# Three blocks of each head's gate projection, ScalarE's sigmoid and two u turns, placed behind the triangular products

### What is the reference?

```python
def sb_block(q, k, v, q_pos, k_pos):
    z = jnp.einsum('bqhd,bkhd->bhqk', q, k, preferred_element_type=jnp.float32) * (SB_HEAD_DIM ** -0.5)
    mask = (k_pos[None, :] < q_pos[:, None])[None, None]
    log_keep = jnp.where(mask, jax.nn.log_sigmoid(-z), 0.0)
    log_after = lax.cumsum(log_keep, axis=3, reverse=True) - log_keep
    w = jnp.where(mask, jnp.exp(jax.nn.log_sigmoid(z) + log_after), 0.0)
    return jnp.einsum('bhqk,bkhd->bqhd', w.astype(v.dtype), v)
...
    proj = xn @ w_in
    q, k, v, p_rw, gate_sb, gate_rw = jnp.split(proj, IN_SPLITS, axis=-1)
...
    mixed = (jax.nn.sigmoid(gate_sb) * (o_sb.reshape(B, T, SB_WIDTH) @ w_branch_sb)
             + jax.nn.sigmoid(gate_rw) * (o_rw @ w_branch_rw))
```

### What was edited?

On TensorE 13 of the 16 gate blocks stay where they were, and three run after the triangular products. On ScalarE the sigmoid, the store of the gate and the high split of the next head's K weights come behind the copy of V's last rows and the three exponentials. On VectorE turn 6 comes behind the `SPL` chain, ahead of turn 7, which was there already.

```diff
                 mm.then_inc(S["vt_ready"], 1)
-                project(3)
+                pe.wait_ge(S["at_acc_free"], UNITS * i + 3 + 1)
+                gate = unit_product(pe, W, 3, acc[1], xh, xl, UNITS, i)
+                for _ in range(KB - 3):
+                    next(gate)
                 pe.wait_ge(S["vtm_evac"], 2 * i + 1)
                 pe.transpose(psR[0:DEC, 1, 0:P], VT[:, SEQ:T], cst["ident"][:, :]).then_inc(S["vt_ready"], 1)
...
                 tri(lambda b: z_at(0, b * P), (0, 1, 2, 3), cols).then_inc(S["tri_ready"], 1)
+                for mm in gate:
+                    pass
+                mm.then_inc(W.used, 2)
...
                 act.activation(NA[:, :], NA[:, :], ACT.Ln, bias=1.0).then_inc(S["act_sp"], 1)

+                act.wait_ge(S["vt_ready"], 2 * i + 2)
+                act.activation(VTM[0:DEC, 4, :], psR[0:DEC, 1, 0:P], ACT.Copy).then_inc(S["vtm_evac"], 1)
+                for n, b in enumerate("ABC"):
+                    act.wait_ge(S["tri_ready"], 3 * i + n + 1)
+                    act.activation(WT[:, zcols[b]], zbank[b], ACT.Exp).then_inc(S["wt_exp"], 1)
                 W.wait_used(act, 3, UNITS, i)
                 act.wait_ge(S["gate_stored"], 16 * i + 16)
                 act.activation(GB[:, :].rearrange("p (h t) -> p h t", h=2), acc[1][:, :, 0:H2],
                                ACT.Sigmoid).then_inc(S["at_acc_free"], 1)
                 act.wait_ge(S["at_acc_free"], UNITS * i + 6)
                 act.dma_start(gates_d[bass.ds(i, 1)].rearrange("a p n -> (a p) n"), GB[:, :]).then_inc(S["gate_stored"], 16)
                 W.split_hi(act, 5, UNITS, i)
-                act.wait_ge(S["vt_ready"], 2 * i + 2)
-                act.activation(VTM[0:DEC, 4, :], psR[0:DEC, 1, 0:P], ACT.Copy).then_inc(S["vtm_evac"], 1)
-                for n, b in enumerate("ABC"):
-                    act.wait_ge(S["tri_ready"], 3 * i + n + 1)
-                    act.activation(WT[:, zcols[b]], zbank[b], ACT.Exp).then_inc(S["wt_exp"], 1)
...
-                for c in range(TURNS - 1):
+                for c in range(TURNS - 2):
                     R.turn(dve, c, i)
                 dve.wait_ge(S["act_sp"], 2 * i + 2)
...
                 ch.end()
-                R.turn(dve, TURNS - 1, i)
+                for c in range(TURNS - 2, TURNS):
+                    R.turn(dve, c, i)
```

### What does the profiler show before the change?

One profiled execution on the slowest core, in us unless ns is written; L12 is line 12 of the kernel. 1 busy time (PEld: TensorE's weight loads), 2 busy tenths in 40 slices (PEclk: granted clock), 3 DMA queues, 4 the chain that ended last, 5 costly groups with the idle time before them and its releaser, 6 DMA issues. The chain is left out here.

```text
span 4964.2 us, 90896 instructions
## 1 busy us (share of the span) xinstructions
PE 4705.5 (95%) x35388; PEld 4529.8 (91%) x35388; DVE 2917.7 (59%) x4666; ACT 1411.4 (28%) x1816; POOL 2253.0 (45%) x878
## 2 busy tenths in 40 slices
PE   6999889999999799969999989999999999999998
PEld 5999888888989798969998989999999999999997
DVE  4333245555554433338778946647777777777775
ACT  3323322222222221122333333322333323323322
POOL 2222222212221133334442245547777777777773
PEclk8999999999999999989999999989999999999999
DMA  6999833333333277943234465548788888887883
GB/s 225 337 343 333 313 111 131 122 129 131 121 123 123 73 239 255 338 161 110 103 117 157 188 231 156 162 156 304 288 304 296 293 303 290 297 302 287 304 297 124
DMA packets 343105, 1077.01 MB, mean 217 GB/s; under 512 B 99328, under 2 KB 152960, under 8 KB 263808
## 3 DMA queue, kind: packets, MB, share of 16 engines
q1 hardware_dynamic: 291120, 782.96, 45.7%
q0 software_dynamic: 36864, 268.45, 14.5%
q10 hardware_dynamic: 14928, 22.84, 1.2%
HBM read 876.84 MB, written 197.29 MB: 216 GB/s over the span
## 5 line engine op out<-in xcount | busy, mean ns | idle before, releaser
L154 POOL TENSOR_TENSOR wlo<-raw,whi 128x2048 fp32r<-128x2048 f32 x170 | 785.9, 4623 | 2037.6 <-ACT whi L150 1778.5
L168 POOL TENSOR_TENSOR wlo<-raw,whi 128x1024 fp32r<-128x1024 f32 x432 | 1042.8, 2414 | 505.4 <-ACT whi L164 502.4
L164 ACT ACTIVATE whi<-raw 128x1024 fp32r<-128x1024 f32 x432 | 458.0, 1060 | 1042.8 <-PE psS L236 409.9
L236 PE MATMUL accs<-xh,whi 128*128 128x272 f32 x2624 | 575.1, 300 | 77.4 <-DMA at_before<-in_cst 40.5
L2151 DVE SCALAR_TENSOR_TENSOR Y<-R,HD,Y 128x2048 f32<-128x2048 f32 x127 | 461.3, 3632 | 218.6 <-DMA R<-in_v,IDX 213.1
L236 PE MATMUL accs<-xh,wlo 128*128 128x272 f32 x2624 | 544.8, 289 | 0.0
L236 PE MATMUL accs<-xl,whi 128*128 128x272 f32 x2624 | 544.1, 289 | 0.0
L236 PEld LDWEIGHTS accs<-xh,whi 128*128 128x128 f32 x2624 | 414.0, 189 | 101.4 <-issue 58.1
L236 PE MATMUL psS<-hh,wlo 128*128 128x416 f32 x1408 | 497.5, 353 | 0.0
L236 PE MATMUL psS<-hh,whi 128*128 128x416 f32 x1408 | 493.9, 351 | 0.0
L236 PE MATMUL psS<-hl,whi 128*128 128x416 f32 x1408 | 492.0, 349 | 0.0
(11 more groups left out here) (397 smaller groups left out, 9703.2 us busy)
## 6 DMA issues: line engine op xcount, KB each, us to landing
raw<-in_u SPq DMA_DIRECT2D x128, 1024.0 KB, 5.0
raw<-in_v SPq DMA_DIRECT2D x128, 1024.0 KB, 5.8
raw<-in_w_in SPq DMA_DIRECT2D x82, 1024.0 KB, 8.1
at_UI<-in_u SPq DMA_DIRECT2D x64, 1024.0 KB, 9.0
u_d<-at_UO SPq DMA_DIRECT2D x256, 256.0 KB, 6.2
g_d<-STG SPq DMA_DIRECT2D x8, 3328.0 KB, 10.3
Ge<-g_d SPq DMA_DIRECT2D x64, 416.0 KB, 8.4
wo_UI<-in_u SPq DMA_DIRECT2D x24, 1024.0 KB, 9.1
```

The source lines that it names most:

```text
L154: pool.tensor_tensor(self.lo[:, c % 2, :], self.raw[:, c % 2, :], self.hi[:, c % 2, :].bitcast(F32), ALU.subtract).then_inc(self.split_don ...
L164: act.activation(self.half(self.hi, c, h), self.half(self.raw, c, h), ACT.Copy).then_inc(self.hi_done, 1)
L168: pool.tensor_tensor(self.half(self.lo, c, h), self.half(self.raw, c, h), self.half(self.hi, c, h).bitcast(F32), ALU.subtract).then_inc(se ...
L236: mm = pe.matmul(out, w(k), x(k, n), start=a, stop=z)
```

### What were the times without the change?

| | |
|---|---|
| time before, median of 3 runs | 4964.0 us (4960.96 to 4967.25) |
| the profiled execution: its time, its span | 4965.98 us, 4964.2 us |
| PE / PEld busy share of the span | 95% / 91% |
| DVE / ACT / POOL busy share | 59% / 28% / 45% |
| DMA moved, mean over the span | 1077.01 MB, 217 GB/s |

### What did the forecast say?

TensorE was taken to set the pace in the attention heads; filling its wait gave 8 heads x 2.16 us = 17 us off, less a little, so 4948 us, range 4938 to 4963.

### What happened to the run time?

The edit hardly moved the run time (-0.4%).

The kernel with the change takes 4945.88 us (median of 6 runs, 4941.63 to 4947.4) against 4965.84 us before, measured beside it: 0.996 times, interval 0.995 to 0.9971, 20 us less. The profiled execution has a span of 4945.6 us against 4964.2 us; TensorE is busy for 4702.4 us of it in place of 4705.5 us.

A forecast was written before the change was run, and what follows sets the result against it.

The forecast's parts named there:

- The three gate blocks fill TensorE's wait ahead of the product with V: In each attention head, three gate blocks (2.23 us) fill TensorE's 2.16 us wait, 17 us off in 8 heads.
- SPL is complete in time if the u turn goes behind it: Ahead of the triangular products: SPL complete some 1.5 us earlier, near 384.8; thirteenth gate block ends near 385.4; no new wait.
- The transfers fit: DMA side: store and load issued about 3.5 us later; a head 2.2 us shorter asks for about 354 GB/s, just fitting.
- The way to the slower side that was named: Later store delays weights; TensorE waits ahead of the triangular products; 1.5 us a head net, 4976 us; chance of slower 0.09.
- The late weight split costs nothing: Sigmoid, its table load and one weight split come later, but the next product needing them is about 12 us away.

### Why was the prediction right in the time and wrong in the account?

The time fell by 20 us, and 4945.88 us lies in the range that was given (4938 to 4963). The steps, one by one:

- **The three gate blocks fill TensorE's wait ahead of the product with V, 2.16 us a head, 17 us in all: right for the wait, wrong for what brings the time.** The three blocks take 2.34 us, and the wait went from 17.6 us to 0 in eight heads. But ScalarE's new order alone (the copy of V's last rows and the three exponentials ahead of the sigmoid and the weight split), with every gate block ahead of the triangular products as before, already took 15.8 us off, and the whole change on the same chip 18.9 us. The change with all its gate blocks put back ahead of the triangular products still took 16.5 us off. This is the step that failed: the gain was put down to the blocks, and ScalarE's part of the change was counted only as something that does no harm.
- **The main cause is ScalarE's new order, which brings most of the gain without any block being moved.** It frees VectorE's masks from GpSimd's split, and with the shorter wait TensorE keeps its clock. In the kernel before, GpSimd's split of the next K weights ran beside VectorE's masks, the last step ahead of the product with V, in six of eight heads, so the masks took 1.40 us or more in place of 0.93 us and TensorE waited 2.21 us or more in place of 1.74 us. The new order of ScalarE puts that split behind the masks. Putting GpSimd's split alone behind the masks took 13.2 us off, with nothing else changed. Of the 15.8 us of ScalarE's order, 3.7 us are this wait itself and 1.9 us a wait in the first head for SPL, the input of the triangular products; about 10 us are the clock, which the prediction left out: TensorE's busy time in the triangular products and the product with V was 111.3 us in place of 121.6 us. Before, four of the six heads whose masks ran beside the split fell to 1.2 GHz in the product with V, right behind the wait; the two heads with the short wait had fallen in the triangular products, ahead of it. With ScalarE's order none of the eight did. That the clock goes with the length of this wait is shown by adding a write of VectorE ahead of the masks to ScalarE's order alone, which made the wait 0.39 us longer with the split still clear of the masks: six heads fell in the product with V, the busy time was 124.8 us, and the time was 4970.2 us against 4967.24 us before. In all ten profiled executions together, the clock fell in the product with V behind 11 of 15 waits of 2.08 us or more, and in none of the other 65 heads, with waits of 1.75 us or less. Why four of the 15 kept the clock stays open; a longer wait also shifts all that follows it, and that was not varied by itself.
- **Where the blocks' share went.** Over ScalarE's order the blocks and the u turn behind SPL take away another 13.9 us of waiting and yet bring only about 3 us (with one block behind in place of three, the gain was already 18.7 us). In the change five of eight heads fall to low clock late in the triangular products, four of them without any wait ahead: busy time 119.5 us against 111.3 us. That gives back 8 us of it, and 1.8 to 2.8 us of waiting for SPL another part. Before against after hides this, since one loss of clock stands in place of another: the busy time was 121.6 us before and 119.5 us after, so that the wait of 17.6 us looks like nearly the whole gain. The blocks without ScalarE's new order were not measured. The quickest head that kept the clock took 63.78 us in the change, 65.10 us with ScalarE's order alone and 65.57 us before; in the change, one that lost it took 64.80 us or more. What makes the heads from the fourth on fall, and not the first three, was not found.
- **SPL is complete in time if the u turn goes behind it: right, with small waits in some heads.** It was complete 0.7 us ahead of the triangular products in one head after (372.41 and 373.09 us), and all waits for it are 1.8 us in eight heads. With the turn put back ahead of it and all else as changed they were 7.2 us, and the gain was 16.7 us.
- **The transfers fit: right.** The sync queue's wait for the product with V shrank from 29.2 us in five heads to 12.0 us in four but did not vanish, and a head of the change ran at 354 GB/s. (The prediction put the DMA engines at 97% to 98%; the head at 355 GB/s showed 99%.) The way to the slower side that was named, late weights that hold up SPL, did not grow: in eight heads ScalarE waited 10.6 us for weights against 13.4 us before, and TensorE 1.8 us for SPL against 1.9 us.
- **The late weight split costs nothing: right inside the heads, not at their end.** After the last head GpSimd's split now ends last, 0.3 us ahead of the next phase's first load, which starts 6.1 us after TensorE's last product in place of 3.3 us, 2.8 us more, once. Before and after (timeline):

```profile
602.86 0.40 PE L559 MATMUL psS<-WT,VTM 32*128 32x32 f32 x2
...
606.58 0.35 SPq L728 DMA_DIRECT2D rw_ident<-in_cst  x1
```

```profile
582.18 0.40 PE L565 MATMUL psS<-WT,VTM 32*128 32x32 f32 x2
...
583.85 4.50 POOL L154 TENSOR_TENSOR wlo<-raw,whi 128x2048 fp32r<-128x2048 f32 x1 [22.31 <-ACT whi L150]
...
588.66 0.35 SPq L735 DMA_DIRECT2D rw_ident<-in_cst  x1
```

So the forecast time held by luck, because two errors offset each other: a gain of the clock and of shorter masks was not seen, and the blocks brought far less than the wait that they filled. Two of the rows that the prediction used gave a sign of it: the wait was 1.74 us in the head that it read, and not the mean of 2.16 us, and a whole head had a mean granted clock of 0.97.

The Trainium skill (GPSIMD Engine Reference, section Specifications) says that GpSimd shares SBUF interfaces with VectorE and names VectorE instructions with two SBUF inputs as a case of contention. The masks have two such inputs, and the trace agrees: the largest of them took 877 ns in the mean of eight heads before, six of them with the split beside it, and 425 ns clear of the split. The Trainium skill also says (TensorE: Matmul & The Clock Gate, section What's actually happening) that TensorE's clock is gated by how busy the engine has been recently. ScalarE's order alone and the same with the wait made longer agree: no head at low clock with 1.74 us of waiting, six with 2.13 us. The falls of the change in the triangular products, in four heads with no wait ahead, are not accounted for by waiting.

### What carries over to other kernels?

When several instructions move at once, undo each by itself before one of them is given the credit: here the part that was moved only to make room brought 15.8 of 18.9 us. A short wait of TensorE can cost more than its length, as it can take the clock of the products around it along, so read the granted clock of the stretch behind each wait and price a wait by both. And look at what runs beside the instruction that ends a wait: a bulk GpSimd operation that overlapped VectorE's masks by 0.6 to 1.2 us a head was worth 13.2 us when it was moved by itself.

### What did the hardware show that was not expected?

- 0.39 us more of waiting ahead of the product with V in each of eight heads, 3.1 us in all, cost about 19 us: from 15.8 us below the kernel before to 3.0 us above it, each set against the kernel before on the same chip.
- Work in place of a wait did not secure the clock: with no wait left ahead of the product with V, five of eight heads still fell to 1.2 GHz in the last triangular products, in both profiled executions of the change (heads 4 to 8). With ScalarE's order, all gate blocks ahead of the triangular products and a wait of 1.74 us behind them, these products kept 2.4 GHz in seven heads of eight with u turn 6 behind SPL and in all eight with it ahead.
- One VectorE mask of 128x256 took 425 ns clear of GpSimd's 128x2048 subtraction, and 877 ns in the mean of eight heads where it ran beside six of them.
